# ScalarE's logarithms and exponentials from one combined function table, in a two-layer hybrid decoder step

**Profile.** One profiled execution on the slowest core, in us unless ns is written; L12 is line 12 of the kernel. 1 busy time (PEld: TensorE's weight loads), 2 busy tenths in 40 slices (PEclk: granted clock), 3 DMA queues, 4 the chain that ended last, 5 costly groups with the idle time before them and its releaser, 6 DMA issues.

```text
span 2047.1 us, 35375 instructions
## 1 busy us (share of the span) xinstructions
PE 1859.3 (91%) x14277; PEld 1775.1 (87%) x14277; DVE 1181.6 (58%) x1755; ACT 871.9 (43%) x1304; POOL 186.1 (9%) x226
## 2 busy tenths in 40 slices
PE   4999998987999999979999989959999999999983
PEld 4989987787999999979988878849999999999973
DVE  4765444565333233356744347558788788788773
ACT  6532133544222222256222336336555556556542
POOL 2022200000200000010321001000000000000021
PEclk9999999898999999989999889979999999999995
DMA  4311021112952223222111211237778678678673
GB/s 151 91 46 34 30 74 56 37 56 73 385 217 91 81 93 112 77 65 85 40 34 33 73 56 46 68 106 243 236 249 271 216 249 274 214 250 271 215 217 84
DMA packets 74993, 271.20 MB, mean 132 GB/s; under 512 B 13728, under 2 KB 16176, under 8 KB 72832
## 3 DMA queue, kind: packets, MB, share of 16 engines
q1 hardware_dynamic: 63328, 219.77, 33.6%
q0 software_dynamic: 11552, 49.81, 7.3%
HBM read 234.22 MB, written 35.32 MB: 132 GB/s over the span
## 4 chain that ended last, share of the span: by engine, by line
PE 77%; DVE 11%; ACT 5%; issue 3%; DMA 2%; POOL 1%; SPq 0%; DVEq 0%; POOLq 0%; ACTq 0%
PE ps L647 75%; DVE sb_w_lo L2324 3%; DVE sb_s L1680 2%; ACT sb_s L1203 2%; DVE sb_afg L2360 1%; ACT sb_w_hi L1196 1%; DVE sb_s L1688 1%; DVE sb_w_lo L1677 1%; PE ps L1135 1%; DMA sb_w_raw<-in_wd 1%; ACT L1203 1%; DVE sb_h_lo L1680 0%; PE ps L1125 0%; DMA sb_rows<-rows_y,sb_token_slot 0%; DVE sb_x L1680 0%
## 5 line engine op out<-in xcount | busy, mean ns | idle before, releaser
L647 PE MATMUL ps<-sb_h_hi,sb_w_hi 128*128 128x260 f32 x1904 | 558.3, 293 | 31.6 <-DVE sb_h_lo L1680 20.8
L647 PE MATMUL ps<-sb_h_hi,sb_w_lo 128*128 128x260 f32 x1904 | 547.8, 288 | 0.0
L647 PE MATMUL ps<-sb_h_lo,sb_w_hi 128*128 128x260 f32 x1904 | 547.5, 288 | 0.0
L647 PEld LDWEIGHTS ps<-sb_h_hi,sb_w_hi 128*128 128x128 f32 x1904 | 370.0, 194 | 42.9 <-issue 24.8
L647 PE MATMUL ps<-sb_hg,sb_w_hi 128*128 128x320 f32 x1408 | 378.2, 353 | 15.2 <-DVE sb_w_lo L2324 8.4
L1614 ACT ACTIVATE sb_w_hi<-sb_w_raw 128x1024 fp32r<-128x1024 f32 (+1 forms) x241 | 276.1, 1146 | 251.6 <-PE ps L647 233.4
L1196 ACT ACTIVATE sb_w_hi<-sb_w_raw 128x1024 fp32r<-128x1024 f32 (+2 forms) x141 | 150.6, 1070 | 546.0 <-PE ps L647 545.9
L647 PEld LDWEIGHTS ps<-sb_h_lo,sb_w_hi 128*128 128x128 f32 x1904 | 369.9, 194 | 1.2 <-issue 1.0
L647 PEld LDWEIGHTS ps<-sb_h_hi,sb_w_lo 128*128 128x128 f32 x1904 | 369.4, 194 | 0.0
L1677 DVE TENSOR_TENSOR sb_w_lo<-sb_w_raw,sb_w_hi 128x1024 fp32r<-128x1024 f32 (+2 forms) x141 | 177.7, 1261 | 318.9 <-ACT sb_w_hi L1196 318.8
L647 PE MATMUL ps<-sb_hg,sb_w_lo 128*128 128x160 f32 x1408 | 331.6, 236 | 0.0
(11 more groups left out here) (282 smaller groups left out, 2432.6 us busy)
## 6 DMA issues: line engine op xcount, KB each, us to landing
sb_w_raw<-in_wgu SPq DMA_DIRECT2D x223, 512.0 KB, 4.2
sb_w_raw<-in_wd SPq DMA_DIRECT2D x80, 704.0 KB, 7.1
sb_w_raw<-in_wz SPq DMA_DIRECT2D x62, 512.0 KB, 3.5
rows_y<-sb_s POOLq DMA_DIRECT2D x16, 1280.0 KB, 33.3
sb_w_raw<-in_wo SPq DMA_DIRECT2D x16, 384.0 KB, 3.1
rows_y<-sb_x POOLq DMA_DIRECT2D x16, 320.0 KB, 5.6
sb_x<-in_xT SPq DMA_DIRECT2D x8, 260.0 KB, 5.7
rows_h<-sb_rows POOLq DMA_DIRECT2D x5, 416.0 KB, 5.1
```

Source lines behind the costliest of these rows:

```text
L647: return pe.matmul(out, lhsT, rhs, start=start, stop=stop, skip_group_check=True)
```

**Starting point.**

- time, median of 3: 2045.66 us (2043.82 to 2046.89)
- the profiled execution: time, span: 2048.75 us, 2047.1 us
- TensorE busy (matmul): 1859.3 us, 91%
- VectorE busy: 1181.6 us, 58%
- ScalarE busy: 871.9 us, 43%
- chain that ended last, by engine: TensorE 77%, VectorE 11%, ScalarE 5%, issue 3%

**Task.**

```python
for l in range(DEPTH):
    h = _rmsnorm(x, g_mix[l])
    y, st = _mix(h, ...)      # mlstm | gated delta | short conv | gla, then w_out
    x = x + y
    h = _rmsnorm(x, g_ffn[l])
    x = x + (_swiglu(h, ...) if l % 2 == 0 else _moe(h, ...))
return _rmsnorm(x, g_final), new_states

def _rmsnorm(x, g):  return x * rsqrt(mean(x * x) + EPS) * g
def _headnorm(o, w): return o * rsqrt(mean(o * o) + EPS) * w      # per head, three mixers
def _l2norm(x):      return x * rsqrt(sum(x * x) + EPS)           # q, k of the gated delta rule
# ScalarE's functions: sigmoid(mo), silu(qkv), silu(gz), silu(lr), sigmoid(gb), the SiLU of SwiGLU;
# log_sigmoid and softplus as abs, exp and ln; exp of the decays; rsqrt(v) as exp(-0.5 * ln(v))
```

**Modification.** Every pair of logarithm and exponential now finds both in the set `natural_log_exp_and_others`. It is loaded by name at the program's start, behind the first unit's sigmoid of a layer, behind each part of the convolution's SiLU, behind each of the mixers' two late gates, behind the dense SwiGLU's last SiLU and behind the experts. The loads by name of `exp_and_others` and of `natural_log` go; in the norm of queries and keys (`silu`, then `l2q`) the one load that stood behind the squares now stands ahead of them. Sigmoid and SiLU sets are loaded as before.

```diff
--- before.py
+++ after.py
@@ -1199,6 +1199,8 @@
 
                 act.preload_act_table_set(name)
 
+            LOGEXP = "natural_log_exp_and_others"
+
             def ex(out, in_, func, name="a_ord", **kw):
                 return inc(act.activation(out, in_, func, **kw), name)
 
@@ -1219,6 +1221,7 @@
                     act.activation(halves(ra), ps[64:68], ACT.Identity, bias=pr("gate_b", slice(64, 68)))
                     act.activation(halves(rb), ps[96:100], ACT.Sigmoid)
                     ex(halves(RA[96:128, :]), ps[0:32], ACT.Copy, "z_evac")
+                    table(LOGEXP)
                 elif u < 7:
                     j = u - 1
                     act.activation(CB[:, j, 3:3 + HALF], ps[:, 0, :], ACT.Copy)
@@ -1326,14 +1329,13 @@
                 if part:
                     own(act, "z_evac")
                     ex(GZ, GZ, ACT.Silu, "silu_a")
-                    table("exp_and_others")
+                table(LOGEXP)
 
             def l2q(l):
                 own(act, "silu_a")
                 W(act, "rows_v", l)
                 for i in range(2):
                     ex(LS[i], CB[:, 2 * i:2 * i + 2, 0:TOK], ACT.Square, "sq2_a")
-                table("natural_log")
 
             def l2(l, i):
 
@@ -1592,6 +1595,8 @@
                         split_next(2 * f + 1)
                         act.wait_ge(sem["af_v"], e * GF + (f + 1))
                         ex(Ahi[:, f, :], AF[:, f % 2, :], ACT.Copy, "ahi_a")
+                    if last:
+                        table(LOGEXP)
                     for m in range(KT):
                         if last and m:
                             sq(1, 2, m - 1)
```

**Outcome.** New time over old: 0.9943, so faster.

| | before | after |
|---|---|---|
| median, us | 2047.79 (10 runs, 2043.82 to 2058.78) | 2037.35 (10 runs, 2030.08 to 2042.96) |
| ratio | 1 | 0.9943, 95% interval 0.9926 to 0.9960 |
| span of the profiled execution, us | 2047.1 | 2033.7 |
| ScalarE busy, us | 871.9 | 835.3 |
| table loads | 53 | 25 |

The ratio is taken over all runs and is 11.7 us of 2047.79 (its interval 8.2 to 15.2 us); the two medians alone lie 10.4 us apart. ScalarE's busy time fell by 36.6 us, so about two thirds of what was taken from it did not show in the time.

The account below looks back on a forecast made before the run. TensorE was taken to carry 77% of the chain that ended last, with loads counting only where others wait for the exponential. Gains of 10.3 + 0.9 + 0.1 = 11.3 us gave 2034.4 us, between 2029.5 and 2040.

Parts of the forecast that it names:

- The mechanism: ScalarE's table loads matter only where every other engine waits for a logarithm and the exponential behind it; 1.28 us each.
- each whole load comes off where VectorE idles for longer than the load: RMS norms, last head norms, router, final norm: VectorE idles 1.89 to 4.87 us, so whole loads come off, 10.3 us.
- the other new loads fall behind work that is released already: New loads outside the query and key norm delay nothing; no time was put in the sum for them.
- The router's term: In the router VectorE waits for two loads, and both come off whole: 2.57 us.
- the mLSTM head norm would give only VectorE's idle time: Two loads go, but VectorE's 0.45 us idle before the multiplication bounds the gain: 0.45 us per layer, 0.9 together.
- the query and key norm would give back what it gains: Load ahead of squares starts TensorE's sums 1.2 us later, against 1.28 saved behind second logarithm: 0.1 us net, both layers.
- The count of loads: By the order of steps, 53 loads before and 25 after, about 36 us less of ScalarE's busy time.

**Why the prediction was right, and where a term was off.**

The forecast was 11.3 us off 2045.66, to 2034.4 us, with 2029.5 to 2040 as its range. Measured were 2037.35 us beside 2047.79 for the kernel before, ratio 0.9943 (0.9926 to 0.9960), which is 11.7 us with an interval from 8.2 to 15.2. The mechanism held. That forecast and measurement agree to 0.4 us is luck in part: one term was missing from the sum and another was too large, as told below, and the interval is wider than both.

The main cause: between a logarithm and the exponential behind it ScalarE loaded another function table, 1.28 us each time, and in three RMS norms, two head norms, the router and the final norm VectorE sat idle for that exponential and TensorE behind VectorE (TensorE's idle time ahead of its next product fell from 5.02 to 3.74 us at the third RMS norm, from 5.88 to 3.69 at the router). With the eight loads there alone put back, 10.3 us of ScalarE's time, the changed kernel took 2046.22 us (ratio 0.9990, 0.9974 to 1.0005); with 23 loads, 29.5 us, put back off that path, where ScalarE was waiting anyway or where TensorE did not wait for what came of it, it took 2037.74 us (0.9943). Three times the busy time cost nothing there that could be measured, so it was where a load stood that counted, and not how busy ScalarE was.

Term by term, by VectorE's idle time ahead of the multiplication that takes the exponential's result:

| stage | forecast gain, us | idle before, us | idle after, us | gain, us |
|---|---|---|---|---|
| first full RMS norm | 1.28 | 4.93 | 3.65 | 1.28 |
| second | 1.28 | 4.87 | 3.36 | 1.51 |
| third | 1.28 | 3.91 | 2.63 | 1.28 |
| last head norm, either layer | 1.28 | 2.80 | 1.52 | 1.28 |
| router | 2.57 | 3.88 | 1.70 | 2.18 |
| final norm | 1.28 | 1.89 | 0.61 | 1.28 |
| mLSTM head norm, layer 0 and 1 | 0.45 | 0.44 and 0.45 | 0 | 0.44 and 0.45 |

- That each whole load comes off where VectorE idles for longer than the load held in the RMS norms, the last head norms and the final norm. Its sum with the router was put at 10.3 us and came to 10.1 (1.28 + 1.51 + 1.28 + 2 x 1.28 + 2.18 + 1.28). The 1.51 us of the second RMS norm hold 0.2 us of TensorE's sums, which took 2.10 us before and 1.87 after.
- That the other new loads fall behind work that is released already left out the start of the program, which the sum put at nothing. In the kernel before, the compiler's load ran from 8.00 to 9.28 us, behind the arrival of the tokens and ahead of the first squares; the changed kernel loads by name at 0.88 us and starts the squares at 7.98. VectorE's first instruction moved from 10.49 to 9.17 us and TensorE's first product from 16.17 to 14.85, 0.15 us behind the end of VectorE's sums in both: 1.32 us, and it is no wait for an exponential. The profile puts TensorE's wait there down to a transfer of constants in the kernel before, and no run put this load back alone, so the term is read from the traces.
- The router's term was mis-sized: 2.57 us forecast for two loads, 2.18 measured. With the first load gone the logarithm there waits 0.41 us for TensorE, whose sums of squares had ended behind the load before. A wait that the load had hidden became the bound.
- That the mLSTM head norm would give only VectorE's idle time, though two loads go there, held: 0.89 us in both layers together, with VectorE's queue full afterwards.
- That the query and key norm would give back what it gains held. The load was moved ahead of the squares, TensorE then idled 1.06 us for the first square in each layer and started its sums 1.22 us later behind the last product (1.34 us from start to start, with 0.12 before), and its pause ahead of the transposes fell by 1.28 us, from 2.45 to 1.17. Net 0.06 us per layer, so the 0.1 forecast for both. With the load behind the squares again the first pause was gone and the second stayed at 1.17 us, so the two are separate costs, and the change as made left this pause on the table twice; that kernel took 2031.54 us (ratio 0.9922, 0.9902 to 0.9942), which overlaps the changed kernel's interval.
- The sum of what the traces show is 10.1 + 0.9 + 0.1 + 1.3 = 12.4 us, with 11.3 forecast, 11.7 measured and 13.4 between the two profiled spans; about 1 us of those spans is not told by these terms. With the eight loads back, the kernel was still about 2 us faster than the one before (0.9990), near the 2.3 us of the terms that it kept, though its interval reaches to no difference.
- The count of loads was right, 53 and 25.

The Trainium skill, "ScalarE: Activation LUTs", section "What ACT_TABLE_LOAD costs", puts a load at about 1283 ns, and the trace agrees: 1283 ns in every group. The same section adds a drain of about 1380 ns for a switch. In the second RMS norm before the change no such time is seen, and the measurement decides here: the logarithm started at 486.78 us and took 0.69, the load at 487.49 and took 1.28, the exponential at 488.79.

```profile
486.78 0.69 ACT L1203 ACTIVATE sb_s<-ps,sb_con 128x520 f32<-128x520 f32 x1 [1.96 <-PE ps L647]
487.49 1.28 ACT L1203 ACT_TABLE_LOAD   x1
488.79 0.64 ACT L1203 ACTIVATE sb_s<-sb_s 128x520 f32<-128x520 f32 x1
```

And the changed kernel at the same place, where the two follow each other with no load between them:

```profile
481.26 0.69 ACT L1205 ACTIVATE sb_s<-ps,sb_con 128x520 f32<-128x520 f32 x1 [3.03 <-PE ps L647]
481.99 0.64 ACT L1205 ACTIVATE sb_s<-sb_s 128x520 f32<-128x520 f32 x1
```

**What to carry to other kernels.**

Price a table load by what the engine that takes the result was doing meanwhile: the gain here was at most the smaller of the load's 1.28 us and that engine's idle time, and nothing where ScalarE waits ahead of the function anyway. The idle time is not enough by itself: in the first of each layer's head norms VectorE idled 1.28 us longer with a load put back (2.93 us, with 1.65 in the changed kernel), made it up at its next wait, and the time stayed. So follow the result to the engine that carries the chain, here TensorE. Look also at loads that the compiler puts behind the arrival of data: the first one of this program cost 1.32 us there and nothing once it ran while the data were under way. When loads are taken out, look at where the remaining ones have moved: a load belongs behind the last operation that someone waits for, and not in front of it. Here one that slid ahead of two squares made TensorE's sums start 1.22 us later in each layer.

**What the runs showed that was not expected.**

Two traces with the same TensorE program can differ by a microsecond or two at one place through the clock. In a unit of the second layer's projection, behind small products of the gated delta rule, the products were granted the full 2.4 GHz in the changed kernel, and fell to the 1.2 GHz level for most of the stretch in the kernel with 23 loads put back off the path. Ahead of it TensorE had run at full clock in both: a unit's products, and then small ones on 4 and 64 partitions. The windows of the changed kernel, and below those of the kernel with the 23 loads (stretch, us, PE busy and count, granted clock, DMA share, GB/s):

```profile
1028.40:1032.00 3.60, 3.60 (x27) 1.00 0.00 0
1032.00:1035.00 3.00, 3.00 (x26) 1.00 0.56 175
```

```profile
1030.00:1033.70 3.70, 3.70 (x26) 0.99 0.06 9
1033.70:1038.00 4.30, 4.30 (x26) 0.61 0.34 118
```

All but three of the 26 products are the same in the two second windows; matched one by one, 24 of them took 2.88 us and 4.40 us, from start to start. Why the clock fell in one and not in the other stays open; no load of a table stands in the chain there. Such stretches are a reason to read a step of 1 us from its own place in the trace and not from the difference of two spans.
